# Order of the score and value products in the attention groups of a two-layer trunk

### Which function is being tuned?

```python
# latent
logits = jnp.einsum('bhqd,bhkd->bhqk', qb, k).astype(F32) * scale
p = jax.nn.softmax(jnp.where(mask, logits, NEG_INF), axis=-1)
return jnp.einsum('bhqk,bhkd->bhqd', p.astype(v.dtype), v)
...
# differential
def probs(qb, kk):
    logits = jnp.einsum('bhqd,bhkd->bhqk', qb, kk).astype(F32) * scale + bias
    return jax.nn.softmax(jnp.where(mask, logits, NEG_INF), axis=-1)
a = probs(q1b, k1) - lam * probs(q2b, k2)
return jnp.einsum('bhqk,bhkd->bhqd', a.astype(v.dtype), v)
...
mix = jnp.concatenate([o_mla, o_swa, o_sb, o_df], axis=-1) @ w_out[layer]
```

### What was edited?

In `scores` the loop over the two tiles of queries moves outside the loop over the four heads or maps. In `apply` the loop over the two tiles of keys moves outside the loop over the two heads, and one wait for the second head's copy, ahead of all products, takes the place of a wait before each head's products. The number of products, their shapes and their destinations stay.

```diff
             def scores(l, g, q, k, rows, q_at, k_at):
                 if l or g != "df0":
                     pe.wait_ge(lg_free, gcount(l, g) - 1)
-                for i in range(4):
-                    r0, cq_ = q_at(i)
-                    _, ck_ = k_at(i)
-                    for t in range(NT):
+                for t in range(NT):
+                    for i in range(4):
+                        r0, cq_ = q_at(i)
+                        _, ck_ = k_at(i)
                         ins = mm(lg[:, i, T * t:T * t + T], q[r0:r0 + rows, cq_, P * t:P * t + P],
                                  k[r0:r0 + rows, ck_, :], start=True, stop=True)
                 ins.then_inc(lg_full, 1)
@@
                 b = bank(("av", l, grp, c))
-                for h in (2 * c, 2 * c + 1):
-                    u = hcount(l, grp, h) - 1
-                    pe.wait_ge(pt_free, u + 1)
-                    r0 = HD * (h % 2)
-                    for kt in range(NT):
+                pe.wait_ge(pt_free, hcount(l, grp, 2 * c + 1))
+                for kt in range(NT):
+                    for h in (2 * c, 2 * c + 1):
+                        u = hcount(l, grp, h) - 1
+                        r0 = HD * (h % 2)
                         ins = mm(b[r0:r0 + HD, 0:T], v[:, kt, v_col(h):v_col(h) + HD],
                                  ptS[:, u % 4, T * kt:T * kt + T], start=(kt == 0), stop=(kt == NT - 1))
                 ins.then_inc(misc_full, 1)
```

### What does the profiler show before the change?

How to read it: one execution, slowest core, us unless ns; L and a number is a source line. 1 busy time by engine, 2 the same in 40 slices (tenths; PEclk the granted TensorE clock), 3 DMA queues, 4 the chain that set the end, 5 groups by cost and what they waited for, 6 DMA issues and landing times.

```text
span 1575.2 us, 18981 instructions
## 1 busy us (share of the span) xinstructions
PE 1416.5 (90%) x6532; PEld 1122.7 (71%) x6533; DVE 1130.7 (72%) x1250; ACT 884.0 (56%) x1218; POOL 30.7 (2%) x53
## 2 busy tenths in 40 slices
PE   2898885999997898767999999999999999999993
PEld 2576643888886686436887878878878788787882
DVE  4358845877775355435888888879889798888895
ACT  0222524433433325436777777777777777777772
POOL 3020001000000000000000000000000000000000
PEclk9998887999998899887999999999999999999997
DMA  9877533778676252042999989989999899998950
GB/s 287 248 200 259 211 105 97 269 264 294 244 248 213 80 205 90 27 135 98 365 331 327 361 289 369 343 315 360 334 322 366 292 365 331 325 365 294 365 222 28
DMA packets 195252, 403.46 MB, mean 256 GB/s; under 512 B 8832, under 2 KB 47968, under 8 KB 195200
## 3 DMA queue, kind: packets, MB, share of 16 engines
q1 hardware_dynamic: 189296, 390.88, 70.0%
q0 software_dynamic: 3824, 9.75, 3.0%
q10 hardware_dynamic: 2080, 2.15, 0.4%
HBM read 399.60 MB, written 3.15 MB: 256 GB/s over the span
## 4 chain that ended last, share of the span: by engine, by line
PE 81%; DVE 8%; DMA 5%; ACT 4%; issue 1%; POOL 1%; SPq 0%; DVEq 0%; ACTq 0%
PE lg L1710 16%; PE lg L1711 16%; PE lg L1712 16%; PE misc L1442 4%; PE lg L1646 3%; DMA reltable<-sB 3%; PE lg L1526 3%; PE lg L1528 3%; PE lg L1527 3%; DMA ring<-in_w_ada 2%; PE misc L1447 2%; PE misc L1694 2%; PE lg L1540 1%; PE misc L1484 1%; PE lg L1541 1%; PE lg L1542 1%
## 5 line engine op out<-in xcount | busy, mean ns | idle before, releaser
L1324 DVE TENSOR_TENSOR w_lo<-ring,w_hi 128x1024 fp32r<-128x1024 f32 x528 | 616.4, 1218 | 94.3 <-ACT w_hi L889 93.4
L889 ACT ACTIVATE w_hi<-ring 128x1024 fp32r<-128x1024 f32 x528 | 528.0, 1058 | 51.2 <-PE lg L1712 51.2
L1710 PE MATMUL lg<-w_hi,h_hi 128*128 128x512 f32 (+1 forms) x768 | 294.5, 384 | 5.8 <-DVE h_lo L1329 5.8
L1712 PE MATMUL lg<-w_hi,h_lo 128*128 128x512 f32 (+1 forms) x768 | 288.2, 375 | 0.0
L1711 PE MATMUL lg<-w_lo,h_hi 128*128 128x512 f32 (+1 forms) x768 | 288.0, 375 | 0.0
L1710 PEld LDWEIGHTS lg<-w_hi,h_hi 128*128 128x128 f32 x768 | 145.2, 189 | 33.8 <-issue 7.7
L1712 PEld LDWEIGHTS lg<-w_hi,h_lo 128*128 128x128 f32 x768 | 144.9, 189 | 28.8
L1711 PEld LDWEIGHTS lg<-w_lo,h_hi 128*128 128x128 f32 x768 | 144.9, 189 | 28.3 <-issue 1.7
L1710 PE MATMUL lg<-w_hi,a_hi 128*128 128x512 f32 x352 | 141.3, 401 | 0.0
L1711 PE MATMUL lg<-w_lo,a_hi 128*128 128x512 f32 x352 | 139.5, 396 | 0.0
L1712 PE MATMUL lg<-w_hi,a_lo 128*128 128x512 f32 x352 | 138.7, 394 | 0.0
(11 more groups left out here) (290 smaller groups left out, 1676.7 us busy)
## 6 DMA issues: line engine op xcount, KB each, us to landing
ring<-in_moe_w_gate SPq DMA_DIRECT2D x88, 1024.0 KB, 5.0
ring<-in_moe_w_up SPq DMA_DIRECT2D x88, 1024.0 KB, 5.1
ring<-in_moe_w_down SPq DMA_DIRECT2D x88, 1024.0 KB, 5.0
ring<-in_w_ada SPq DMA_DIRECT2D x48, 1024.0 KB, 7.4
ring<-in_w_in SPq DMA_DIRECT2D x16, 1024.0 KB, 8.8
ring<-in_ffn_w_gate SPq DMA_DIRECT2D x11, 1024.0 KB, 5.2
ring<-in_ffn_w_up SPq DMA_DIRECT2D x11, 1024.0 KB, 5.0
ring<-in_ffn_w_down SPq DMA_DIRECT2D x11, 1024.0 KB, 5.2
```

Source lines behind the costliest of these rows:

```text
L889: A(w_hi[:, h % SPLITS, :], half_slot(ring, h), ACT.Copy).then_inc(hi_ready, 1)
L1324: V.tensor_tensor(half_slot(w_lo, h), half_slot(ring, h), w_hi[:, h % SPLITS, :].bitcast(F32), ALU.subtract).then_inc(lo_ready, 1)
L1710: mm(out_, hi, wh[:, c0:c0 + n], start=first, stop=False)
L1712: ins = mm(out_, lo, wh[:, c0:c0 + n], start=False, stop=last)
```

### How fast was the old version?

| what | value |
|---|---|
| time before, median of 3 | 1576.66 us (1576.12 to 1578.0) |
| span of the profiled execution | 1575.2 us |
| TensorE matmul busy | 1416.5 us, 90% |
| TensorE weight load busy | 1122.7 us, 71% |
| VectorE busy | 1130.7 us, 72% |
| ScalarE busy | 884.0 us, 56% |
| TensorE's share of the chain that ended last | 81% |

### Faster or slower?

About level: a run takes 0.40% more time than it did.

The changed kernel takes 1583.03 us (median of 6 runs, 1580.19 to 1587.72), beside 1577.07 us (6 runs, 1576.12 to 1578.0) for the kernel before. The ratio is 1.0040, with a 95% interval of 1.0026 to 1.0055: some 6 us slower. The profiled execution of the changed kernel took 1586.31 us (span 1584.5 us), which is one of its longer ones, so its trace shows the loss larger than the median has it.

A forecast was written before the change was run, and what follows sets the result against it. The prediction took TensorE to be on the chain of waits for most of the two mixing sublayers. 1.6 us lost less 1.0 us gained made 0.6 us later: 1577.2 us, no change, range 1574.0 to 1580.5 us.

The forecast's parts named there:

- Heads on different rows already overlap in the old order: Score blocks: heads already overlap; at most 0.3 us to gain in each of eight blocks, 2.4 us in all; 1.0 taken.
- The direct price of the new wait: Value blocks: first head waits for the second copy too; new order ends within 0.1 us, 1.6 us lost over 16.
- The strongest way to a slower kernel: Value blocks: the whole 0.48 us wait paid in all 16, 7.7 us, 1584.4 us; slower by over 0.2%: chance 0.13.
- The sum, 1.6 us lost and 1.0 us won: Whole kernel: value-block loss less score-block gain leaves it 0.6 us later, which goes through to the end.

### Why was the prediction wrong?

The prediction was "no change, 1577.2 us", with a range of 1574.0 to 1580.5 us. The kernel became 0.40% slower (1577.07 to 1583.03 us), outside the range. The main cause is one moved wait: all value products of a block now wait for the second head's copy, where the first head used to start on the first copy. With that wait alone in the otherwise old kernel, the time was 1584.35 us beside 1578.18 (ratio 1.0047, 1.0033 to 1.0060); with both new orders but a wait for each head's copy, it was 1576.91 us (0.9994, 0.9985 to 1.0003).

- **Heads on different rows already overlap in the old order.** Right, and the gain left was sized too high. Eight 64-row score products (16 records) took 2.10 us and those of 32 rows 1.17 us in the old order, against 216 ns for each record on 128 rows, or 3.46 us for 16. Alternating heads brought them to 2.00 and 1.15 us. The prediction took 1.0 us of gain in all; from these blocks it is 4 x 0.10 + 4 x 0.02 = 0.5 us if all ran at full clock, and with the new score order alone the kernel took 1577.18 us, not told apart from before. The Trainium skill, "TensorE: Matmul & The Clock Gate", Part 3, section "Measured speedup vs the span model", states a speedup of 3.07 for four packed row tiles of 32 rows, there with 512 columns. By that rule, the trace agrees: 3.46 / 1.17 = 3.0, with 256 float32 columns and in head-by-head order.
- **The direct price of the new wait is about 0.1 us in a block.** Right. The block from its first transpose to the work behind it grew from 2.84 to 2.94 us, and by 0.09 to 0.10 us in each of the ten blocks that ran at a like clock in both traces; the second head's copy set its end already, and the two heads run side by side on different columns (1.08 us for eight records, 4 x 216 ns and a tail). 16 blocks make 1.6 us.
- **The strongest way to a slower kernel was put as the full wait for the second copy, 16 x 0.48 = 7.7 us, 1584.4 us.** The time, 1583.03 us, came near that number, but not in that way: in none of those ten blocks was more than 0.10 us of the wait paid. That the two agree is chance.
- **The sum, 1.6 us lost and 1.0 us won, was taken at a fixed clock. This is the step that failed.** With both sizes as measured it would be 1.6 - 0.5 = 1.1 us, and the kernel lost 6 us. The prediction read the granted clock only in stretches where it was 1.00, and put no term in for what a longer pause does to it, though the kernel before was at a mean of 0.88 between 100 and 260 us and of 0.84 between 600 and 730 us, where the value products lie. The pause ahead of the value products grew from 0.39 to 0.88 us at the upper of the clock's two levels (2.4 GHz), and from none to 0.84 us where the transposes ran wholly at the lower one (1.2 GHz). In the second layer, the stretch from the stick-breaking transposes to the output projection grew from 24.55 us at a mean clock of 0.79 to 26.87 us at 0.68: 0.4 us of the 2.32 are the direct delay of four blocks, and the rest goes with work that ran at the lower level, as eight transposes at 1.97 instead of 1.04 us. Between profiles this stretch varies by 0.6 us: the two other kernels that wait for each head's copy took 23.95 and 23.96 us there.

That more than the products' later start makes the loss is shown by filling the pause. With the whole change and two useless 128x128 transposes in the pause (idle 0.57 instead of 0.88 us), the kernel took 1578.20 us, ratio 1.0004 (0.9994 to 1.0013) where the change alone has 1.0040. Of the 5.7 us between them the direct delay explains 1.6 at most; about 4 us came back along with TensorE's clock, whose mean rose from 0.939 to 0.944 in the runs of the change to 0.943 to 0.948 with the filler, against 0.948 to 0.950 with a wait for each head. Whether the shorter pause brought the clock back, or the 0.10 us by which each block also ended earlier, is argued and not shown, as the filler did both. The Trainium skill, "TensorE: Matmul & The Clock Gate", section "A second HAM failure mode: psum-queue depth-cycling", tells, for a kernel that cycles through its PSUM banks, of short idle times between groups of matmuls, frequent enough that the clock swings between its levels; by that section, the traces agree here, with pauses of 0.84 to 0.91 us in 14 of the 16 value blocks.

What stays open: how the loss is spread over the stages in a typical run. In the first layer, from the transposes of the first value block to the last 16 records of the output projection, the profiled run of the change took 96.77 us against 89.69, 7.1 us more. The one with the wait alone took 88.69 us there, about as long as the kernels with two waits (88.3 us in two other profiles), and lost 3.2 us in the stretch behind it, where no value block lies. In the second layer both were slower, by 2.3 and 1.9 us in the stretch from the stick-breaking transposes to the output projection. Each kernel has one profile, so only the medians and the mean clocks of the runs carry the total. Nor was it tried whether a filler in the kernel before, whose pauses are 0.4 us, would make that one faster.

### What carries over to other kernels?

Where two producers feed one block of TensorE work, keep a wait for each ahead of its own first use, also when the end of the block is set by the later one: merging the two waits left the block's end where it was within 0.10 us and still cost 0.4%. In a stage where the granted clock moves between its levels, price a change by the idle time that it adds to TensorE as well as by when the products end, and widen the range for it, since the kernel can then scatter more too (six runs of the change lie within 7.5 us, 27 of the kernel before within 3.8 us). Alternating between row groups gains little where the groups already overlap: compare the block's length with its number of records times 216 ns, the cost of one on all 128 rows, before reordering.

### What did the runs show of the hardware?

- Eight records on two groups of 64 output columns took 1.09 us head by head and 1.08 us alternating, and 16 records on four groups of 32 rows took 1.17 and 1.15 us. The groups hardly needed to alternate in the program: four records in a row for one group did not hold up the others by more than 0.1 us in a block.
- An added pause of 0.5 us, 16 times in a kernel of 1577 us, lowered the mean granted clock from 0.947 to 0.950 in runs without it to 0.941 to 0.943. Two transposes in each pause (0.38 us at the upper level) took the time back to a ratio of 1.0004, where it was 1.0040 without them.
- At the upper level the kernel before paused for 0.4 us ahead of most value products. Where its transposes took 1.97 us instead of 1.04, at the lower level, it did not pause at all, as ScalarE had made the first copy meanwhile. A wait for both copies brought a pause of 0.84 us there.
